# Reordering the opening of a hybrid pooling / gating decoder layer on eight cores

## The edit

It changes the opening only. The order of PE's work was v of tile 0, half of the fold, half of u, the other half of each, gating products, pooled, v of tile 1, output projection, u and pooled of tile 1. It becomes v of tile 0, v of tile 1, fold, gating products, pooled, u, then two pooled projections of tile 1 and the output projection with the rest between. The transposed x of tile 1 is loaded before the pool weights, and `wu` after them; the pool weights lie in the last two ring buffers instead of `aT[0:8]`, which holds the x of tile 1. The fold's evictions alternate between ACT and DVE. The gating products of tile 0 have four buffers instead of two, so that all four can be made before u is there; the multiplication with u stands after the windowed sums. The output projection takes the pooled channels first and the gated ones last. The first 16 columns of the windows go to POOL in tile 0 too. `wv` comes in two loads instead of four, behind the identity.

```diff
--- before.py
+++ after.py
@@ -305,10 +305,11 @@
                 S.dma("sp", kept, src, reads=[f"ring{s}"], writes=[f"scr{i}"])
 
 
-        wpT_sb = aT[:, 0:8, :].rearrange("p a k -> p (a k)").rearrange("p (g k) -> p g k", g=4)
+        wpT_sb = ring[:, RING - 2:RING, :].rearrange("p s k -> p (s k)").rearrange("p (g k) -> p g k", g=4)
+        WPT = [f"ring{RING - 2}", f"ring{RING - 1}"]
         XT = [f"xT{q}" for q in range(4)]
-        WV = [f"wv{q}" for q in range(4)]
-        WU = ["wu0", "wu1"]
+        WV = ["wv0", "wv1"]
+        WU = ["wu"]
         WO = [f"wout{q}" for q in range(4)]
 
         def staging(i):
@@ -326,7 +327,12 @@
             return gur[:, h % 2, :], [f"gu{h % 2}"]
 
         tri = aT[:, 21, :].bitcast(F32)[:, 0:128]
-        OUT_K = (4, 5, 6, 7, 3, 2, 1, 0)
+        OUT_K = (3, 2, 1, 0, 4, 5, 6, 7)
+
+        def t1_buf(mt, h):
+            if mt == 0 and h >= 2:
+                return staging(2 + h)
+            return t1r[:, h % 2, :], [f"t1{h % 2}"]
 
         def prologue():
             load_x(0, "sp")
@@ -335,23 +341,23 @@
             S.task("dve", lambda v: v.memset(ones[:], 1.0), writes=["ones"])
             for g in range(4):
                 S.task("dve", lambda v, g=g: v.memset(xp[:, g, 0:16], 0.0), writes=[f"xp{g}"])
-            S.dma("pool", wv[:, 0:2, :], wv_d[:, 0:2, :], writes=["wv0"])
             S.dma("pool", ident[:], ident_d, writes=["ident"])
-            for q in range(1, 4):
-                S.dma("pool", wv[:, 2 * q:2 * q + 2, :], wv_d[:, 2 * q:2 * q + 2, :], writes=[f"wv{q}"])
+            for q in range(2):
+                S.dma("pool", wv[:, 4 * q:4 * q + 4, :], wv_d[:, 4 * q:4 * q + 4, :], writes=[f"wv{q}"])
             load_x(2, "pool")
             load_x(3, "pool")
-            S.dma("pool", aT[:, 8, :].rearrange("p (g d) -> p g d", g=4), poolw_d, writes=["aT8"])
-            S.dma("pool", wpT_sb, wpT_d, writes=[f"aT{i}" for i in range(8)])
+            load_xT(1)
             S.dma("pool", t1r[:, 0, :].rearrange("p (h t) -> p h t", h=4), swT_d, writes=["t10"])
             S.dma("pool", tri, triu_d, writes=["aT21"])
-            for q in range(2):
-                S.dma("pool", wu[:, 4 * q:4 * q + 4, :], wu_d[:, 4 * q:4 * q + 4, :], writes=[f"wu{q}"])
+            S.dma("pool", aT[:, 8, :].rearrange("p (g d) -> p g d", g=4), poolw_d, writes=["aT8"])
+            S.dma("pool", wpT_sb, wpT_d, writes=WPT)
             S.dma("pool", sbT[:], sbT_d, writes=["sbT"])
             S.dma("pool", t1r[:, 1, :].rearrange("p (h t) -> p h t", h=4), bsB_d, writes=["t11"])
             S.dma("pool", sgT[:], sgT_d, writes=["sgT"])
             S.dma("pool", scT[:], scT_d, writes=["scT"])
             S.dma("pool", icf[:], icf_d, writes=["icf"])
+            S.dma("pool", wu[:], wu_d, writes=["wu"])
+            load_wout(1)
             S.task("act", lambda a: a.activation(out=pC[:, 0, 0:1], in_=mhalf[:], func=AF.Gelu),
                    reads=["mhalf"], writes=["pC0"])
 
@@ -378,27 +384,16 @@
         def v_first(blocks):
 
             bks = [bank() for _ in blocks]
-            for q in range(4):
+            for q in range(2):
                 for b in blocks:
                     def f(t, q=q, b=b):
-                        for k in range(2 * q, 2 * q + 2):
+                        for k in range(4 * q, 4 * q + 4):
                             ins = t.matmul(ps[:, bks[b], :], lhsT=xT[:, k, b * 128:(b + 1) * 128], rhs=wv[:, k, :],
                                            start=(k == 0), stop=(k == 7))
                         return ins
                     S.task("pe", f, reads=[XT[b], WV[q]], writes=[bn(bks[b])] if q else (),
                            excl=() if q else [bn(bks[b])])
             return bks
-
-        def u_first(q, bks):
...
         def mask_sgu():
             S.task("dve", lambda v: v.tensor_tensor(out=wsT[:], in0=t1r[:, 0, :].rearrange("p (h t) -> p h t", h=4),
@@ -418,9 +413,9 @@
                     in1=t1r[:, 1, h * 128:(h + 1) * 128], op0=ALU.mult, op1=ALU.add),
                     reads=["sbT", "t11"], excl=[bn(b)], writes=["bias"])
 
-        def fold_pool(kks):
+        def fold_pool():
             wpT = wpT_sb
-            for kk in kks:
+            for kk in range(8):
                 b = bank()
 
                 def f_w(t, kk=kk, b=b):
@@ -428,9 +423,13 @@
                         ins = t.matmul(ps[:, b, g * 128:(g + 1) * 128], lhsT=wpT[:, g, kk * 128:(kk + 1) * 128],
                                        rhs=aT[:, 8, g * 128:(g + 1) * 128], start=True, stop=True)
                     return ins
-                S.task("pe", f_w, reads=[f"aT{i}" for i in range(9)], excl=[bn(b)])
-                S.task("act", lambda a, kk=kk, b=b: a.activation(out=wp[:, kk, :], in_=ps[:, b, :], func=AF.Copy),
-                       excl=[bn(b)], writes=[f"wp{kk}"])
+                S.task("pe", f_w, reads=WPT + ["aT8"], excl=[bn(b)])
+                if kk % 2:
+                    S.task("dve", lambda v, kk=kk, b=b: v.tensor_copy(out=wp[:, kk, :], in_=ps[:, b, :]),
+                           excl=[bn(b)], writes=[f"wp{kk}"])
+                else:
+                    S.task("act", lambda a, kk=kk, b=b: a.activation(out=wp[:, kk, :], in_=ps[:, b, :], func=AF.Copy),
+                           excl=[bn(b)], writes=[f"wp{kk}"])
 
         def out_first(pair):
 
@@ -551,11 +550,10 @@
                     out=mixT[:, g, :], in0=src[:, 16:528], scalar=1.0 / w, in1=xp[:, g, 16:528],
                     op0=ALU.mult, op1=ALU.subtract), reads=[sn, xn], writes=[f"mix{g}"])
                 if first:
-                    eng = "pool" if mt else "dve"
-                    S.task(eng, lambda v, src=src: v.tensor_tensor(out=pC[:, g, :], in0=src[:, 16:32],
+                    S.task("pool", lambda v, src=src: v.tensor_tensor(out=pC[:, g, :], in0=src[:, 16:32],
                                                                      in1=icf[:, g, :], op=ALU.mult),
                            reads=[sn, "icf"], writes=[f"pC{g}"])
-                    S.task(eng, lambda v: v.tensor_tensor(out=mixT[:, g, 0:16], in0=pC[:, g, :], in1=xp[:, g, 16:32],
+                    S.task("pool", lambda v: v.tensor_tensor(out=mixT[:, g, 0:16], in0=pC[:, g, :], in1=xp[:, g, 16:32],
                                                             op=ALU.subtract),
                            reads=[f"pC{g}", xn], writes=[f"mix{g}"])
             c["rest"] = windows
@@ -575,12 +573,13 @@
                 S.task("pe", f, reads=["vh0", "vh1", "vh2", "vh3", "wsT"], excl=[bn(bk)])
 
             def post():
-                bk, s2 = c["bk"], h % 2
+                bk = c["bk"]
+                t1, t1n = t1_buf(mt, h)
                 S.task("dve", lambda v: v.scalar_tensor_tensor(
-                    out=t1r[:, s2, :].rearrange("p (b t) -> p b t", b=4),
+                    out=t1.rearrange("p (b t) -> p b t", b=4),
                     in0=ps[:, bk, :].rearrange("p (b t) -> p b t", b=4), scalar=sgT[:, h:h + 1],
                     in1=bias[:, h, :].unsqueeze(1).to_broadcast([128, 4, 128]), op0=ALU.mult, op1=ALU.add),
-                    reads=["sgT", "bias"], excl=[bn(bk)], writes=[f"t1{s2}"])
+                    reads=["sgT", "bias"], excl=[bn(bk)], writes=t1n)
             return pe, post, 1
 
         def it_u(mt, h, bk0=None, early=False):
@@ -610,9 +609,9 @@
 
             def mix():
                 ap, names = gu_buf(mt, h)
-                S.task("dve", lambda v: v.tensor_tensor(out=mixT[:, 4 + h, :], in0=t1r[:, h % 2, :], in1=ap,
-                                                        op=ALU.mult),
-                       reads=[f"t1{h % 2}"] + names, writes=[f"mix{4 + h}"])
+                t1, t1n = t1_buf(mt, h)
+                S.task("dve", lambda v: v.tensor_tensor(out=mixT[:, 4 + h, :], in0=t1, in1=ap, op=ALU.mult),
+                       reads=t1n + names, writes=[f"mix{4 + h}"])
             c["rest"] = mix
             return (pe if bk0 is None else None), post, 1
 
@@ -920,6 +919,13 @@
             center(r, hr[:, gb % H_RING, :], name3)
             finish(r, gb, name3, [(0, 512), (512, D)])
 
+        O = [it_o(0, b, done=True) for b in range(4)]
+        N = [it_on(0, b) for b in range(4)]
+        P = {g: it_p(1, g, early=True) for g in range(4)}
+        V = [it_v(1, b, early=True) for b in range(4)]
+        T = [it_t(0, b) for b in range(4)]
+        U = [it_u(1, h, early=True) for h in range(4)]
+
         prologue()
         xT_first((0, 1))
         bks = v_first((0, 1))
@@ -930,47 +936,35 @@
             run_slot([it_vn(0, b)])
         for b in (2, 3):
             run_slot([it_v(0, b)])
-        fold_pool(range(4))
-        bks = [bank() for _ in range(4)]
-        u_first(0, bks)
-        fold_pool(range(4, 8))
-        u_first(1, bks)
-        load_wout(2)
-        load_xT(1)
-        for q in (3, 1, 0):
+        for q in (0, 2, 3):
             load_wout(q)
         S.dma("pool", g1B[:], g1B_d, writes=["g1B"])
```

(39 more changed lines are left out.)

## The program it belongs to

```python
def reference(x, w_in, ..., ln2_g, ln2_b):          # x: (32, 2048, 1024) float32
    proj = jnp.einsum('bsd,dc->bsc', x, w_in[l])    # 512 pooled columns, 512 u, 512 v
    xp = proj[..., :POOL_WIDTH]
    zg = jax.nn.gelu(proj[..., POOL_WIDTH:], approximate=False)
    pooled = causal_multiscale_pool(xp)             # trailing means over 2/4/8/16, minus the token
    pool_out = jnp.einsum('bsgc,gcd->bsgd', pooled, pool_w[l]) * pool_scale[l]
    sgu_out = spatial_gating(zg, ...)               # u * (tril(W_s) LN(v) + b), chunks of 128
    mix = jnp.einsum('bsc,cd->bsd', concat(pool_out, sgu_out), w_out[l])
    h = layer_norm(alpha * x + mix, ln1_g[l], ln1_b[l])
    return layer_norm(alpha * h + swiglu_ffn(h, w_gate_up[l], w_down[l]), ln2_g[l], ln2_b[l])
```

## The kernel as it stood

| | before |
|---|---|
| time, median of the runs | 2452.39 us |
| profiled execution: time, span | 2452.1 us, 2450.5 us |
| spans of the 8 cores | 2446.4 to 2450.5 us |
| busy PE, DVE, ACT, POOL | 98%, 61%, 17%, 7% of the span |
| opening (first FFN matmul starts) | 95.91 us |
| PE busy from 0 to 100 us | 75.28 us |

### One profiled run, no edit

One profiled execution on the slowest core, in us unless ns is written; L12 is line 12 of the kernel. 1 busy time (PEld: TensorE's weight loads), 2 busy tenths in 40 slices (PEclk: granted clock), 3 DMA queues, 4 the chain that ended last, 5 costly groups with the idle time before them and its releaser, 6 DMA issues.

```text
span 2450.5 us, 33836 instructions; the slowest of 8 cores (2446.4 to 2450.5 us)
## 1 busy us (share of the span) xinstructions
PE 2409.7 (98%) x11447; PEld 1103.9 (45%) x11447; DVE 1491.8 (61%) x2364; ACT 415.3 (17%) x682; POOL 177.6 (7%) x328
## 2 busy tenths in 40 slices
PE   6999999999999999999999999999999999999997
PEld 3444444444444444444444444444444444444443
DVE  4773756647476474855647566475764747656454
ACT  3211212112121111211202111121111212112010
POOL 3111110000000000000000000000100000000000
PEclk9999999999999999999999999999999999999999
DMA  9789995455545555454555545555445554554553
GB/s 172 137 168 203 239 222 198 152 163 181 144 158 147 166 174 150 155 164 154 163 155 161 158 146 163 163 180 142 161 142 171 171 151 157 152 157 155 156 188 103
DMA packets 161817, 400.94 MB, mean 164 GB/s; under 512 B 67024, under 2 KB 67152, under 8 KB 159600
## 3 DMA queue, kind: packets, MB, share of 16 engines
q1 hardware_dynamic: 93456, 331.92, 41.1%
q0 software_dynamic: 13136, 52.70, 13.4%
q10 hardware_dynamic: 55056, 14.16, 3.4%
HBM read 384.21 MB, written 50.86 MB: 178 GB/s over the span
## 4 chain that ended last, share of the span: by engine, by line
PE 94%; DVE 2%; DMA 2%; issue 1%; POOL 0%; ACT 0%; DVEq 0%; POOLq 0%; ACTq 0%
PE ps L697 25%; PE ps L700 25%; PE ps L809 23%; PE ps L630 8%; PE ps L473 4%; PE ps L596 4%; PE ps L517 4%; DMA sb_wu<-wu 1%; DMA sb_ring<-w_down 1%; PE ps L572 1%; PE ps L397 0%; PE ps L442 0%; DVE sb_lnst L231 0%; DVE sb_pA L546 0%; DVE sb_pB L546 0%
## 5 line engine op out<-in xcount | busy, mean ns | idle before, releaser
L697 PE MATMUL ps<-sb_hT,sb_ring 128*128 128x512 bf16 x2816 | 665.2, 379 | 0.4 <-ACT sb_xp L527 0.4
L700 PE MATMUL ps<-sb_hT,sb_ring 128*128 128x512 bf16 x2816 | 665.2, 379 | 0.0
L809 PE MATMUL ps<-sb_ring,sb_aT 128*128 128x512 bf16 x2728 | 593.0, 379 | 2.1 <-DMA sb_ring<-w_down 2.1
L700 PEld LDWEIGHTS ps<-sb_hT,sb_ring 128*128 128x128 bf16 x2816 | 275.6, 98 | 332.2
L697 PEld LDWEIGHTS ps<-sb_hT,sb_ring 128*128 128x128 bf16 x2816 | 275.3, 98 | 331.9 <-issue 0.9
L809 PEld LDWEIGHTS ps<-sb_ring,sb_aT 128*128 128x128 bf16 x2728 | 266.4, 98 | 322.8 <-issue 3.2
L711 DVE SCALAR_TENSOR_TENSOR sb_silr<-sb_silr,ps 128x512 f32<-128x512 f32 x352 | 241.4, 686 | 273.4 <-ACT sb_silr L709 272.8
L709 ACT ACTIVATE sb_silr<-ps 128x512 f32<-128x512 f32 x352 | 207.5, 594 | 866.0 <-PE ps L700 684.4
L822 DVE SCALAR_TENSOR_TENSOR sb_hr<-sb_hr,ps 128x512 f32<-128x512 f32 x124 | 76.9, 682 | 454.0 <-PE ps L809 454.0
L714 DVE SCALAR_TENSOR_TENSOR sb_aT<-sb_silr,ps 128x512 bf16<-128x512 f32 x352 | 242.1, 688 | 63.5 <-DVE sb_silr L711 62.3
L241 POOL TENSOR_TENSOR sb_lnst<-sb_lnst,sb_mhalf 128x1 f32<-128x1 f32 x191 | 111.3, 583 | 1710.5 <-DVE sb_lnst L238 1710.5
(11 more groups left out here) (99 smaller groups left out, 1060.3 us busy)
## 6 DMA issues: line engine op xcount, KB each, us to landing
sb_ring<-scr_gu SPq DMA_DIRECT2D x315, 512.0 KB, 3.7
sb_ring<-scr_dn SPq DMA_DIRECT2D x144, 512.0 KB, 3.7
out<-sb_hr SPq DMA_DIRECT2D x63, 512.0 KB, 3.4
sb_hr<-x SPq DMA_DIRECT2D x61, 512.0 KB, 5.3
sb_ring<-w_gate_up POOLq DMA_DIRECT2D x37, 512.0 KB, 13.0
sb_xT<-xT POOLq DMA_DIRECT2D x14, 1024.0 KB, 11.4
scr_gu<-sb_ring SPq DMA_DIRECT2D x22, 512.0 KB, 10.6
sb_ring<-w_down POOLq DMA_DIRECT2D x16, 512.0 KB, 16.0
```

Of the source, the lines that this page charges most:

```text
L697: ins = t.matmul(ps[:, bg, :], lhsT=ring[:, s, 256 * k:256 * k + 128], rhs=hT[:, k, :], start=(k == 0), stop=(k == 7))
L700: ins = t.matmul(ps[:, bu, :], lhsT=ring[:, s, 256 * k + 128:256 * k + 256], rhs=hT[:, k, :], start=(k == 0), stop=(k == 7))
L809: ins = t.matmul(ps[:, bd[b], :], lhsT=aT[:, k, b * 128:(b + 1) * 128], rhs=ring[:, s, 512 * kk:512 * kk + 512], start=(k == 0), stop=(k = ...
```

## A guess before measuring

TensorE is busy nearly all the time behind the opening, so only the wait chain before the feed-forward (loads, then VectorE) can gain: start at 88 instead of 95.91 us, 8 us less, giving 2444.5 us, range 2439 to 2451.

## On the chip

The edit hardly moved the run time (-0.26%).

The changed kernel takes 2446.89 us in the median, against 2452.72 us for the kernel before in the same set of runs: a ratio of 0.9974, 95% interval 0.9965 to 0.9983, so 6.4 us less (4.2 to 8.6). The medians are over all executions, the ratio leaves out those (two of ten before, one of ten after) in which one die ran at a lower clock. The predicted time was 2444.5 us, the range 2439 to 2451 us.

The account below looks back on a forecast made before the run.

Parts of the forecast that it names:

- pool weights at 33 us: Opening loads: the pool weights land some 7 us later, behind the x of tile 1, at about 33 us.
- VectorE's products at 37 to 38: Opening: fold and gating products give VectorE its start at about 37 to 38 us instead of 41.12.
- all channels mixed at 57: VectorE after gating, windows and products with u: mix complete at about 57 us, against 61.2.
- first output block at 60: TensorE's output projection: first block done at about 60 us, against 62.4.
- feed-forward at 88: End of the opening: first feed-forward matmul at 88 us, 8 us earlier than 95.91.
- 2.4 us from the first output block: Part of the 8 us: first output block done at about 60 us instead of 62.4.
- 3.7 from the chain: VectorE's evictions, statistics and layer norms: 24.6 us without the 3.66 us gap where TensorE ran at half clock.
- 1.8 behind it: Layer norm to feed-forward: 3.4 rather than 5.2 us, as the last pooled projection no longer stands between.
- a new stretch at half clock: Possible loss, no place named: TensorE at half clock again could take back 3 us.
- A second, smaller term: Ring loads, including the feed-forward's weights: they keep pace since they are issued earlier too, so no loss.
- VectorE's earlier start: Opening: VectorE, idle for 12.28 us until the gating products at 41.12 us, starts at about 37 to 38.

## Looking back

### Why the prediction was right

**The main cause.** The kernel became 6.4 us faster (ratio 0.9974) because the feed-forward starts 8.0 us earlier in the mean of the cores (87.5 against 95.5 us), of which 2.05 us are given back behind its start. The 8.0 us are three parts. The first eviction of the output projection, where VectorE takes the first finished sums from TensorE, comes 3.0 us earlier (59.3 against 62.3 us). The chain of evictions, statistics and layer norms behind it is 3.4 us shorter (24.7 against 28.1 us): VectorE no longer waits 3.66 us for the second output block, which before stood behind a v projection of the next tile that ran at half clock (3.62 us instead of 1.89). From the end of that chain to the feed-forward it takes 1.6 us less (3.5 against 5.1), since the last pooled projection stands earlier.

The first part needs two parts of the change together, as long as the loads come in the new order. With the v projections of the next tile put back behind u, TensorE waited 9.68 us for the pool weights on the slowest core, the first eviction came at 67.4 us, and the kernel took 2456.3 us (ratio 1.0007). With the multiplication by u put back ahead of the windowed sums, TensorE waited 5.3 us there for the pooled channels, the first eviction came at 65.7 us, and the kernel took 2455.6 us (ratio 1.0002). Both first evictions are later than before the change. That these kernels nevertheless start the feed-forward at 95.7 and 95.4 us, where it started before, is a sum of a loss and a gain: from the first eviction to the feed-forward they take 28.3 and 29.7 us, against 33.3 before and 28.3 in the changed kernel.

**Point by point.** The prediction followed the chain and placed its steps well: pool weights at 33 us (34.8 measured), VectorE's products at 37 to 38 (38.35), all channels mixed at 57 (56.0), first output block at 60 (60.3), feed-forward at 88 (88.4 on the slowest core). It forecast 2.4 us from the first output block, 3.7 from the chain and 1.8 behind it, 8 us together; on the slowest core these are 2.1, 3.6 and 1.8 us, 7.5 together.

**What was mis-sized.** The prediction gave the whole 8 us to the total and named a new stretch at half clock, worth 3 us, only as a possibility. It came: in the changed kernel TensorE has no large work left between the last transpositions (0.73 of 4.40 us busy), the granted clock at the start of the feed-forward is 0.50, and up to the 33rd matmul 2.05 us are lost in the mean, 1.5 to 2.7 by core. With two u projections moved between those transpositions seven of eight cores started the feed-forward at full clock. A second, smaller term the prediction put at nothing, since the loads of the feed-forward's weights are issued earlier too: the waits for the `w_down` weights behind the opening were 0.70 us before and 1.24 us after in the mean of the cores, in one trace of each kernel. Start minus these two, 8.0 - 2.05 - 0.54, is 5.4 us, and the mean span of the profiled cores fell by 5.6 (2448.5 to 2442.9 us).

**What was right for another reason.** The prediction counted VectorE's earlier start (41.1 to 38 us) as a step of the gain. It is not where the time ends: VectorE had all channels mixed at 56.0 us, TensorE began the output projection at 56.58 us and waited for no channel. With the pool weights loaded first, VectorE's products came another 3 us forward, and the first eviction stayed at 60.35 us on the slowest core. How much later VectorE could have started was not tried. From the fold to the first eviction TensorE, busy without a break from 34.78 us on, sets the time; from there VectorE's chain of eviction, statistics and layer norm does. In the same way x ahead of the pool weights is not what gains: with the pool weights ahead of the x of the next tile, and the fold and the pooled projections ahead of v, the feed-forward still started 6.6 us earlier than before (ratio 0.9981, interval 0.9971 to 0.9990). What counts is that TensorE has some work whose data is there.

**What stays open.** Whether the time itself gains from full clock at the start of the feed-forward was not resolved: that kernel's ratio, 0.9966 (0.9954 to 0.9979), overlaps the changed kernel's. The second and third part of the 8.0 us were read from the traces and not undone one by one: the order of TensorE's work behind the first output block was not put back alone. Nor was the kernel tried with the loads and TensorE's order of before and VectorE's new order. The windows' first columns on GpSimd, the alternating evictions of the fold and the earlier identity were not tried by themselves.

### What to carry to other kernels

In a stretch that cannot be overlapped, follow two engines at once: an order that frees only one of them moves the wait to the other. When half of such a change is put back and the time is the old one, look at the steps and not only at the total: here both halves left part of the gain in place and lost as much elsewhere. Fill a wait for a load with any work whose data has landed. Look also at what the stretch hands over: a chain of small steps at its end was followed by half clock here, and some TensorE work left for that end moved the half clock ahead of the next stage on most cores. That this shortens the whole time is not shown.

### What the runs showed of the hardware

TensorE's half clock stood behind stretches in which it had done little. In the changed kernel it was busy for 0.73 of 4.40 us, and the granted clock was then 0.50 from 88.4 to 92.0 us; in the kernel before it was busy for 0.77 of 3.70 us, and the granted clock was then 0.50 from 59.6 to 66.0 us. At the start of the feed-forward the eight matmuls went at 420 ns from start to start (88.40 to 91.76 us), later at 215 (94.42 to 96.14 us for eight). The Trainium skill, "TensorE: Matmul & The Clock Gate", Part 1, gives 426.7 and 215.7 ns for 512 columns at 1.2 and 2.4 GHz; the trace agrees within 2%.

The waits for the feed-forward's `w_down` weights fell on one core of each neighbouring pair in the changed kernel: on cores 0, 2, 4 and 6 they were 2.9, 2.2, 2.7 and 1.8 us, on 1, 3, 5 and 7 none. The spans of these four are 2443.7 to 2445.8 us, those of the others 2440.1 to 2442.0, so the slowest core is one that waited, and a gain in the opening is partly spent there. It is no rule: with v put back behind u, cores 6 and 7 both waited, 3.2 and 4.2 us. The Trainium skill, "HBM Reference", Specifications, says that the two cores of a domain share its bandwidth; no run here measures that bandwidth, or shows which cores share one.
